# Keys of a transformer block projected in two passes of four heads, residual rows added by TensorE

**Profiler page.** How to read it: one execution, slowest core, us unless ns; L and a number is a source line. 1 busy time by engine, 2 the same in 40 slices (tenths; PEclk the granted TensorE clock), 3 DMA queues, 4 the chain that set the end, 5 groups by cost and what they waited for, 6 DMA issues and landing times.

```text
span 679.5 us, 7336 instructions; the slowest of 8 cores (670.7 to 679.5 us)
## 1 busy us (share of the span) xinstructions
PE 560.8 (83%) x2614; PEld 252.9 (37%) x2614; DVE 158.0 (23%) x269; ACT 123.7 (18%) x196; POOL 21.6 (3%) x31
## 2 busy tenths in 40 slices
PE   3999999899999999539999999996656765666566
PEld 3888873233248677312333233321212211211112
DVE  3644449646622100203111100111001000000000
ACT  4434412332313121202211111110001000000000
POOL 0100002301020000000000000000000000000000
PEclk9999999898999999668888888888999889999998
DMA  8999959999999999999999999999999999998996
GB/s 241 287 345 317 336 196 298 328 341 312 284 332 336 321 341 338 322 324 312 339 342 315 338 339 319 342 334 324 337 333 332 334 333 314 334 330 291 310 352 232
DMA packets 56836, 216.30 MB, mean 318 GB/s; under 512 B 3488, under 2 KB 3616, under 8 KB 56736
## 3 DMA queue, kind: packets, MB, share of 16 engines
q1 hardware_dynamic: 56576, 215.23, 96.3%
q10 hardware_dynamic: 224, 0.59, 0.4%
HBM read 215.29 MB, written 0.52 MB: 318 GB/s over the span
## 4 chain that ended last, share of the span: by engine, by line
PE 47%; DMA 35%; SPq 9%; DVE 5%; issue 3%; ACT 1%; DVEq 0%; ACTq 0%
PE bank L1233 20%; DMA w_raw<-in_w_down 20%; PE bank L1105 12%; SPq L506 9%; DMA w_raw<-in_w_gate 6%; DMA w_raw<-in_w_up 6%; PE bank L1310 2%; PE bank L1325 2%; PE bank L1311 2%; PE bank L1312 2%; PE bank L1259 2%; DMA resid<-in_x_own 1%; DMA w_raw<-in_w_k 1%; DVE rot_a L835 1%; DVE k_ssq L828 1%
## 5 line engine op out<-in xcount | busy, mean ns | idle before, releaser
L1233 PE MATMUL bank<-w_raw,fn 128*64 128x512 f32 x704 | 185.5, 681 | 28.8 <-DMA w_raw<-in_w_up 14.7
L1233 PE MATMUL bank<-w_raw,hid 128*64 128x512 f32 x344 | 86.2, 622 | 48.0 <-DMA w_raw<-in_w_down 48.0
L1233 PEld LDWEIGHTS bank<-w_raw,fn 128*64 128x64 f32 x704 | 55.7, 152 | 148.2 <-issue 147.6
L626 ACT ACTIVATE bottom<-bank 64x512 f32<-64x512 f32 x37 | 22.0, 594 | 302.7 <-PE bank L1233 288.3
L1233 PEld LDWEIGHTS bank<-w_raw,hid 128*64 128x64 f32 x344 | 25.5, 140 | 108.0 <-issue 107.9
L1233 PE MATMUL bank<-w_raw,own 128*64 128x512 f32 x256 | 63.0, 618 | 0.0
L1105 PE MATMUL bank<-wh,xh 128*128 128x512 f32 x128 | 50.4, 405 | 10.3 <-ACT wh L600 10.3
L1105 PE MATMUL bank<-w_lo,xh 128*128 128x512 f32 x128 | 49.3, 395 | 0.0
L1105 PE MATMUL bank<-wh,w_lo 128*128 128x512 f32 x128 | 48.7, 389 | 0.0
L1233 PE MATMUL bank<-w_raw,mix 128*64 128x512 f32 x128 | 33.7, 675 | 1.1 <-DVE mix L1056 1.1
L1031 DVE TENSOR_TENSOR resid<-bank,resid 64x512 f32<-64x512 f32 x7 | 4.8, 683 | 125.1 <-PE bank L1233 108.5
(11 more groups left out here) (145 smaller groups left out, 392.8 us busy)
## 6 DMA issues: line engine op xcount, KB each, us to landing
w_raw<-in_w_gate SPq DMA_DIRECT2D x44, 1024.0 KB, 19.4
w_raw<-in_w_up SPq DMA_DIRECT2D x44, 1024.0 KB, 21.5
w_raw<-in_w_down SPq DMA_DIRECT2D x43, 1024.0 KB, 12.6
w_raw<-in_w_in SPq DMA_DIRECT2D x32, 1024.0 KB, 22.0
w_raw<-in_w_out SPq DMA_DIRECT2D x16, 1024.0 KB, 18.7
w_raw<-in_w_v SPq DMA_DIRECT2D x8, 1024.0 KB, 17.7
w_raw<-in_w_k SPq DMA_DIRECT2D x7, 1024.0 KB, 22.5
w_raw<-in_x_rows SPq DMA_DIRECT2D x4, 1024.0 KB, 13.1
```

The costliest lines, as they stand in the source:

```text
L626: act.activation(bottom[:, n % 2, :], bank[OWN:P, BANK[b], :], ACT.Copy).then_inc(s_bottom, 1)
L1233: ins = pe.matmul(bank[rows, BANK[b], :], operand[:, skip + k, 0:OWN], w[:, kk * NB:(kk + 1) * NB], start=first and k < 2, stop=last and k ...
```

**Starting point.**

| | before |
|---|---|
| time, median of 3 runs | 685.6 us (685.24 to 686.32) |
| span of the profiled execution, slowest core (core 5) | 679.5 us |
| spans of the 8 cores | 670.7 to 679.5 us |
| PE / PEld / DVE / ACT / POOL busy | 83% / 37% / 23% / 18% / 3% |
| bytes moved by the core's DMA engines | 216.30 MB, mean 318 GB/s |
| chain that ended last | PE 47%, DMA 35%, SPq 9%, DVE 5%, issue 3%, ACT 1% |

**Task.**

```python
xn = rms_norm(x, attn_norm_w)                      # x: 512 tokens x 2048, float32
q, k, v, gate_b, gate_c, hc = split(xn @ w_in)     # six column groups of 1024
q = rope(rms_norm(q, q_norm_w)); k = rope(rms_norm(k, k_norm_w))   # 8 heads x 2 halves of 64
p = softmax(mask(q @ k.T / 8))                     # chunk-causal mask, chunks of 64 tokens
attn = (p[half 0] - lam * p[half 1]) @ v           # 8 heads, value width 128
attn = rms_norm(attn, subln_w) * (1 - lam_init)
conv = gate_b * causal_conv3(gate_c * hc)
h = x + concat(attn, conv) @ w_out                 # the residual rows are x itself
fn = rms_norm(h, ffn_norm_w)
out = h + (silu(fn @ w_gate) * (fn @ w_up)) @ w_down    # D_FF = 5632
```

**Change tried.** The keys are projected in two passes of four heads each, over 4 PSUM banks. The first pass makes the high part of each x tile in a region of its own (`xh`, 32 KB per partition) and the low part in the place of the T unit; both are kept for the second pass. The Q and B units are used between the passes and the C and H units behind them; scores and softmax of heads 0 to 3 run in the second pass. GpSimd adds the squares of x. The ring of places goes from 14 to 10, the four places of `xh` become free for units as the second pass ends with each group. The last group of four x tiles is worked bank by bank in each pass. The load of `x_own` (64x2048 float32) is gone: one matmul of an identity with the raw X unit starts each bank of P and O. P3 moves to the end of the x part, and the keys' weights are read as blocks of `w_in`. The two edge accumulations share a bank.

The diff, cut to its core:

```diff
-STREAM = "T0 K0 K1 T1 K2 K3 T2 K4 K5 T3 K6 K7"
-BEFORE_X = [f"{b}.{m}" for b in ("Q0", "Q1", "C0", "H0", "C1", "H1", "B0", "B1") for m in range(KT // UK)]
-X_PART = "X0 V0 X1 V1 P0.0 P0.1 V2 P1.0 P1.1 X2 V3 P2.0 P2.1 V4 P3.0 P3.1 X3 V5 V6 V7"
+STREAM = "T0 K0.0 T1 K0.1 T2 K0.2 T3 K0.3"
+BETWEEN = [f"{b}.{m}" for b in ("Q0", "Q1", "B0", "B1") for m in range(KT // UK)]
+SECOND = [f"K1.{m}" for m in range(KT // UK)]
+GATES = [f"{b}.{m}" for b in ("C0", "H0", "C1", "H1") for m in range(KT // UK)]
+X_PART = "X0 V0 X1 V1 P0.0 P0.1 V2 P1.0 P1.1 X2 V3 P2.0 P2.1 X3 V4 V5 V6 V7 P3.0 P3.1"
 AFTER_X = [f"O{b}.{m}" for b in range(DB) for m in range(2)]
 AFTER_X += [f"{w}{j}.{m}" for j in range(FB) for w in "GU" for m in range(KT // UK)]
 AFTER_X += [f"D{b}.{m}" for b in range(DB) for m in range(FT // UK)]
-ORDER = STREAM.split() + BEFORE_X + X_PART.split() + AFTER_X
+ORDER = STREAM.split() + BETWEEN + SECOND + GATES + X_PART.split() + AFTER_X
 UNIT_OF = {name: u for u, name in enumerate(ORDER)}
 UNITS = len(ORDER)
...
+GROUP = KT - UK
+CONV_BEHIND = {1: ["P0.0", "P0.1"], 2: ["P1.0", "P1.1"], 3: ["P2.0", "P2.1"], PAIRS - 1: ["P3.0", "P3.1"]}
...
+STEPS = [([f"T{m}", f"K0.{m}"], [f"K0.{m}"], 11.0) for m in range(KT // UK)]
+STEPS += [([name], [name], 1.75) for name in BETWEEN]
+STEPS += [([name], [name, f"T{m}"], 12.6) for m, name in enumerate(SECOND)]
+STEPS += [([name], [name], 3.4) for name in GATES]
...
+BLOCKS = ["Q0", "Q1", "B0", "B1", "C0", "H0", "C1", "H1"] + [f"O{b}" for b in range(DB)]
...
-BANK = {"Q0": 0, "Q1": 1, "C0": 0, "H0": 1, "C1": 0, "H1": 1, "B0": 0, "B1": 1}
-EDGE_BANK = {"C": 2, "H": 3}
+BANK = {"Q0": 4, "Q1": 5, "B0": 4, "B1": 5, "C0": 0, "H0": 1, "C1": 0, "H1": 1}
+EDGE_BANKS = (2, 3)
...
-RING = 14
+RING = 10
+ROWS_HI_FROM = DONE["C1.3"]
+AFTER_KEYS, AFTER_PROBS = DONE["H0.2"], DONE["C1.0"]
+END = len(STEPS)
+PLACES = [("ring", n, 0, END) for n in range(RING)]
+PLACES += [("rot", 0, 0, DONE["K0.2"]), ("rot", 1, 0, DONE["B1.3"])]
+PLACES += [("kt", 0, 0, DONE["Q1.3"]), ("kt", 1, 0, DONE["C0.2"])]
+PLACES += [("qq", 0, 0, DONE["K0.3"]), ("qq", 1, 0, DONE["Q0.3"])]
+PLACES += [("cv", 0, 0, DONE["K0.3"]), ("cv", 1, 0, DONE["O0.1"])]
+PLACES += [("xh", g, DONE[f"T{g}"], END) for g in range(KT // UK)]
+PLACES += [("res", 0, DONE["K0.1"], END)]
+PLACES += [("khi", 0, DONE["K1.3"], ROWS_HI_FROM), ("khi", 1, DONE["C0.1"], END)]
+PLACES += [("kt", n, AFTER_KEYS, END) for n in range(2)]
+PLACES += [("qq", n, AFTER_PROBS, DONE["U0.3"]) for n in range(2)]
+PLACES += [("khi", 0, DONE["X3"], END)]
+PLACES += [("rot", n, DONE["X3"], END) for n in range(2)]
...
+SCORE_AT = {("K1", 3): 0, ("K1", 5): 1, ("H0.1", 0): 2, ("H0.2", 0): 3}
+PROBS_TURN_AT = {("K1", 6): 0, ("K1", 8): 1, ("H0.3", 0): 2, ("C1.0", 1): 3}
+KEY_TURN_AT = {("B0.1", 0): 0, ("B0.1", 1): 1, ("B0.2", 0): 2, ("B0.2", 1): 3,
+               ("C0.3", 0): 4, ("C0.3", 1): 5, ("H0.0", 0): 6, ("H0.0", 1): 7}
+X_SUM_AT = ("Q0.0", 1)
+Q_TURN_AT, EDGE_FACTOR_AT = ("K1", 1), ("K1", 9)
+B_TURN_AT = {("K1", 0): 0, ("K1", 2): 1}
+GATED_TURN_AT = {("C1.2", 0): 0}
+OWN_ROWS_AT = {("H1.2", 0): 0, ("H1.3", 0): 1}
+OWN_ROWS_BEHIND_X = {3: 2, 5: 3}
...
-    wh = [at(f"wh{n}", khi + 6 * n * K, [P, 2 * NB], F32R) for n in range(3)]
-    xh = [at(f"xh{n}", khi + (6 * n + 4) * K, [P, SEQ], F32R) for n in range(3)]
+    wh = [at(f"wh{n}", khi + 2 * n * K, [P, NB], F32R) for n in range(UK)]
+    xh = [at(f"xh{k}", xh_area + 2 * k * K, [P, SEQ], F32R) for k in range(KT)]
...
+            def add_squares(k):
+                pool.wait_ge(s_sq, k + 1)
+                if k == 0:
+                    pool.tensor_copy(acc[:, :], sq[:, :]).then_inc(s_acc, 1)
+                else:
+                    pool.wait_ge(s_acc, k)
+                    pool.tensor_tensor(acc[:, :], acc[:, :], sq[:, :], ALU.add).then_inc(s_acc, 1)
+            for k in range(KT):
+                add_squares(k)
...
+            def key_hi(b, k):
+                wait_tile(act, f"K{b}.{k // UK}", k)
+                if b > 0 or k >= UK:
+                    tile_used(act, b if k >= UK else b - 1, (k - UK) % KT)
+                act.activation(wh[k % UK][:, :], key_w(b, k), ACT.Copy).then_inc(s_whi, 1)
+
             def stream(k):
+                wait_tile(act, f"T{k // UK}", k)
+                act.activation(xh[k][:, :], turned_x(k), ACT.Copy, scale=norm_col(k)).then_inc(s_xhi, 1)
+                key_hi(0, k)
...
+            key_hi(1, 0)
+            key_hi(1, 1)
+            copy_bottom("B1")
+            key_hi(1, 2)
+            key_hi(1, 3)
             act.wait_ge(s_qturn, 1)
+            for k in range(4, 7):
+                key_hi(1, k)
             exp(0, 0)
             exp(0, 1)
+            key_hi(1, 7)
+            key_hi(1, 8)
             exp(1, 0)
             exp(1, 1)
+            act.activation(warm[:, :], ones_col[:, :], ACT.Sqrt).then_inc(s_warm, 1)
+            for k in range(9, KT):
+                key_hi(1, k)
+            for n in range(ST, 2 * ST):
+                k_square(n)
+            k_root(1)
+            act.wait_ge(s_warm, 2)
+            act.activation(warm[:, :], ones_col[:, :], ACT.Exp).then_inc(s_warm, 1)
+            for h in range(4, 8):
+                k_out(h)
+            copy_bottom("C0")
             exp(2, 0)
             exp(2, 1)
+            copy_bottom("H0")
+            edge_out(0)
             exp(3, 0)
             exp(3, 1)
-            copy_bottom("H1")
-            edge_out("H1")
+            a_round(0)
             a_round(1)
+            copy_bottom("C1")
...
-                    act.dma_start(resid[:, :], x_own).then_inc(s_resid, 16)
...
+            def key_lo(b, k):
+                dve.wait_ge(s_whi, KT * b + k + 1)
+                dve.tensor_tensor(key_w(b, k, w_lo), key_w(b, k), wh[k % UK][:, :].bitcast(F32), ALU.subtract).then_inc(s_wlo, 1)
             def stream(k):
+                wait_tile(dve, f"T{k // UK}", k)
+                dve.tensor_scalar(own[:, k, :], turned_x(k)[:, 0:OWN], norm_col(k), None, ALU.mult).then_inc(s_own, 1)
+                dve.tensor_scalar(halo[:, k, HALO:2 * HALO], turned_x(k)[:, OWN:OWN + HALO], norm_col(k), None,
+                                  ALU.mult).then_inc(s_halo, 1)
+                key_lo(0, k)
                 dve.wait_ge(s_xhi, k + 1)
                 dve.wait_ge(s_sq, k + 1)
                 dve.wait_ge(s_own, k + 1)
+                dve.wait_ge(s_halo, k + 1)
                 dve.scalar_tensor_tensor(out=turned_x(k, w_lo), in0=turned_x(k), scalar=norm_col(k),
-                                         in1=xh[k % 3][:, :].bitcast(F32), op0=ALU.mult, op1=ALU.subtract).then_inc(s_xlo, 1)
-                if k == 0:
-                    dve.tensor_copy(acc[:, :], sq[:, :]).then_inc(s_acc, 1)
-                else:
-                    dve.wait_ge(s_acc, k)
-                    dve.tensor_tensor(acc[:, :], acc[:, :], sq[:, :], ALU.add).then_inc(s_acc, 1)
+                                         in1=xh[k][:, :].bitcast(F32), op0=ALU.mult, op1=ALU.subtract).then_inc(s_xlo, 1)
             dve.wait_ge(s_cols, 16)
...
             def rows_rest(p):
                 dve.wait_ge(s_rhi, p + 1)
+                if p % 2 == 0:
+                    dve.wait_ge(s_rown, p // 2 + 1)
...
-                add_resid(f"O{b}", b)
+                add_bottom(resid[:, b * NB:(b + 1) * NB], f"O{b}")
...
+            def key_matmuls(b, k, n, parts):
+                kinds = [(wh[k % UK], xh[k]), (key_w(b, k, w_lo), xh[k]), (wh[k % UK], turned_x(k, w_lo))]
+                for j in parts:
+                    w, xs = kinds[j]
+                    ins = pe.matmul(bank[:, n, :], xs[:, n * P:(n + 1) * P], w[:, :], start=k == 0 and j == 0,
+                                    stop=k == KT - 1 and j == 2)
+                return ins
+            def key_ready(b, k, part):
+                if part == 0:
+                    pe.wait_ge(s_xhi, k + 1)
+                    pe.wait_ge(s_whi, KT * b + k + 1)
+                elif part == 1:
+                    pe.wait_ge(s_wlo, KT * b + k + 1)
+                else:
+                    pe.wait_ge(s_xlo, k + 1)
+            def key_pass(b):
+                for k in range(GROUP):
+                    if b == 1:
+                        side("K1", k)
+                    if k == 0:
+                        for part in range(3):
+                            key_ready(b, k, part)
+                            for n in range(ST):
+                                if b == 1 and part == 0:
+                                    pe.wait_ge(s_kfree, n + 1)
+                                ins = key_matmuls(b, k, n, [part])
+                    else:
+                        for part in range(3):
+                            key_ready(b, k, part)
+                        for n in range(ST):
+                            ins = key_matmuls(b, k, n, range(3))
+                    ins.then_inc(s_used if k % UK == UK - 1 else s_ktile, 1)
+                for n in range(ST):
+                    if b == 1:
```

(149 more changed lines are left out.)

357 lines of the change are left out of this document (148 added, 209 removed).

**After the run.** Change in run time: +1.8%.

| | before | after |
|---|---|---|
| time, median | 685.4 us (685.2 to 686.3) | 698.5 us (697.3 to 699.0) |
| ratio, 95% interval | | 1.0177 (1.0159 to 1.0195): slower, by less than 2% |
| span of the profiled execution, slowest core | 679.5 us (core 5) | 696.6 us (core 0) |
| bytes moved by that core's DMA engines | 216.30 MB | 215.77 MB |
| POOL busy | 21.6 us | 45.8 us |

The account below looks back on a forecast made before the run. The prediction took the kernel to be bound by its loads, at 332 GB/s. Pauses won, bytes saved and a deduction gave 12.0 + 1.6 - 3.5 = 10 us off 685.4 us: 675.5 us, range 671 to 682.

Parts of the forecast that it names:

- Bound by loads, 12.0 us of pauses to be won: Loads bound the kernel, DMA full from 400 to 500 us; three slack 20 us stretches lacked 4.9 + 3.8 + 3.3 us.
- The prediction's own count: At 289 us, 89 units landed without pauses, against 64 to 66 used and 24 held: just the limit.
- 3.5 us off: Deduction from the gain for pauses at the end of the x part or in the second pass.
- TensorE's work up to the end of the x part is the same: Up to the end of the x part, TensorE's work was claimed unchanged, with again 24 places there.
- GpSimd takes the squares at 1.3 us a tile, under the 2.7 us of 12 matmuls, so the first pass stays TensorE's: First key pass: GpSimd's 1.3 us a tile, behind 0.6 us of ScalarE, stays under TensorE's 2.7 us.
- The bytes saved: Dropping 0.52 MB of residual rows was to save 1.6 us of loading at 332 GB/s.
- The strongest way to the other side: Second pass waits for softmax or splits; x part ends 15 us later, full places stop loads: 690 us; slower given 0.10.
- a gain of 10 us: Whole kernel: the predicted net saving, 12.0 + 1.6 - 3.5 = 10 us; faster given 0.85.

**Why the prediction was wrong.**

The cause of the 13 us is this: the change makes TensorE late, by 14 us at the last tile of x that the attention is taken through (284.9 against 270.8 us, medians of the cores), and the loads can run ahead of TensorE only by the places there are. At 300 us core 5 had 83.8 units landed after the change and 88.7 before; 4.9 units at about 3.2 us (1.05 MB at 330 GB/s) are 15.6 us, less 1.6 us for the bytes that the change saves: 14.0 us, against 13.3 us between that core's spans and 13.0 us between the medians. From there to 600 us the loads are busy all the time in both kernels (332 GB/s before and 330 after, core 5), and nothing is won back.

Two runs from opposite sides bear this out. Taking two of TensorE's delays out of the kernel after (squares of x on VectorE, two transposes of the softmax one step later) brought that last tile from 284.9 to 273.1 us and the time from 698.5 to 689.8 us. Adding 64 key matmuls to the kernel before, and nothing else, made its last tile 11.6 us later and took the time to 698.1 us. There the loads stopped in the key stage (92 GB/s from 100 to 120 us) and not at the end of the x part, so that run shows that a delay of TensorE ahead of a stop was paid in full there too, and says nothing of the stop at the end of the x part.

Point by point:

- *Bound by loads, 12.0 us of pauses to be won.* The bound is right: 329 GB/s at a full DMA share from 400 to 500 us. The pauses from 80 to 120 us (8.7 of the 12.0 us) did go, as said. But the pauses went elsewhere, to 120 to 160 us and to 260 to 300 us, and grew from 12.0 to 23.5 us on the slowest core. This is the failed step: a pause was taken for time that a better order gives back, with nothing set against it for a later TensorE. Even with TensorE nearly back in time (last tile at 273.1 us; counting in the 3.6 us of P3's matmuls, which the change moved behind that tile, an estimated 273.1 - 270.8 + 3.6 = 5.9 us late) core 5 had 88.4 units landed at 300 us, no more than the 88.7 of the kernel before. The prediction's own count, 89 units against 64 to 66 used and 24 places, said that there was no room at the end of the x part, and so that any delay of TensorE would be paid; it took 3.5 us off for it instead of asking what TensorE's delay would be.
- *TensorE's work up to the end of the x part is the same.* This is the other half of the failed step, a delay put at nothing, and it missed three terms. The four matmuls for the residual rows take 4.3 us; with the rows loaded again the last tile came 4.5 us sooner (280.4 us), and the time fell by 1.7 us to 696.8 us, hardly clear of noise, since 0.52 MB came back. The waits for the softmax grew to 7.7 us, where the kernel before had none: two transposes moved one step later, with the squares already on VectorE, took 8.1 us off the last tile and 5.2 us off the time. The third is the first pass, in the next point. These terms add up to more than the 14 us, for the 16 matmuls of P3 (3.60 us) no longer lie ahead of that tile, and two waits of the kernel before (3.1 and 1.1 us) are gone.
- *GpSimd takes the squares at 1.3 us a tile, under the 2.7 us of 12 matmuls, so the first pass stays TensorE's.* The sum looked at GpSimd alone. Its add took 1.55 us, and beside it VectorE's low part of x went from 0.745 to 1.315 us on average. TensorE waited 6.0 us for it, at a lower clock afterwards (0.50 from 53 to 58 us), and the pass took 55.7 us instead of the 43.6 us of its matmuls. The move did not even unload VectorE: one tile of x took it 2.60 us with the adds on GpSimd, and 2.32 us with the adds on VectorE again. There the low part took 0.774 us, the last tile came 3.7 us sooner, and the time was 695.0 us, a fall of 3.5 us that lies within the intervals. The Trainium skill (SBUF — State Buffer, Who interferes with whom) states that a VectorE instruction with two inputs in SBUF contends with a GpSimd instruction that reads SBUF; its summary adds that the second to issue blocks until the first has finished. The trace agrees for this operation: a split begun at 25.18 us, behind an add begun at 24.73 us, ended at 26.96 us, 0.55 us behind the end of that add, and took 1.78 us instead of 0.745.
- *The bytes saved.* 1.6 us for 0.52 MB fits the accounts above; no run measured it by itself.
- *The strongest way to the other side*, that waits for softmax or splits make the x part 15 us late and the time 690 us, was the mechanism that came about, with the right size of delay (14 us) and too small a time (698.5 us): it was still reckoned against a gain of 10 us that such a delay does not leave standing. The outcomes without a gain had been given 0.15 in all (0.05 for the same time, 0.10 for slower).

That the split of x is kept over both passes was the other suspect, since it fills places. With most of these places freed behind the first pass (the second pass then reads the wrong tiles of x, with the same matmuls) the kernel took 698.8 us, as the kernel after does (698.5). So the want of places in the second pass moves the pauses and does not set their sum.

Left open: with the squares on VectorE and the two transposes later, the kernel still takes 1.0053 (1.0020 to 1.0086) of the time before. Part of this seems to go with the clock. In its profiled execution two cores had a granted clock of 0.90; on the slower of them the last tile ended at 278.6 us and 85.5 units had landed at 300 us, against 271.9 us and 88.4 units on core 5 (0.99). Its two executions with 0.98 or more on every core took 686.1 and 687.6 us, against 685.9 us for the kernel before beside it. No run tells apart what remains. The two units of P3, used only behind the x part, were not tried by themselves, and neither was the new order with TensorE fully in time.

**What to carry to other kernels.**

Where a stream of loads runs a fixed number of places ahead of its user, find the last point at which the places are all full. Time that the user lost before that point was paid about one for one here, in both orders of the units (11.6 us later cost 12.2 us in the old order; 11.8 us sooner gave back 8.7 us in the new one), and the pauses of the loads ahead of it were not a gain that could be booked. So count first what a change puts on the user (small matmuls, waits at transposes) and only then the pauses. And before work moves from VectorE to GpSimd, look at what VectorE does beside it: the 0.72 us add that left VectorE made its other work on a tile so much longer that the tile took 0.28 us more.

**What the runs showed of the hardware.**

With the squares on VectorE, a single wait of TensorE of 2.7 us was followed by a granted clock of 0.66 over the next 5 us (core 5). The worst such stretch of the kernel after is 53 to 58 us of core 0, behind waits of 1.4 and 1.8 us with three matmuls between them: 0.50, that is 1.2 GHz throughout. Key matmuls came 0.43 us apart there instead of 0.227 us. Not every short wait was followed by a fall: behind single waits of 1.38 us (at 24.5 us) and 1.44 us (at 39.8 us) on the same core the clock stayed at 1.00. With two waits of the softmax shortened by together 5.6 us the last tile of x therefore came 8 us sooner. The Trainium skill (TensorE: Matmul & The Clock Gate, HAM oscillation — how this bites in real kernels) tells of the same loss behind waits for loads that come once in every tile; the rows here show it behind single waits of this size.

Which operation of VectorE pays for an add on GpSimd changed within the pass. VectorE's multiply by a column on 128x64, which reads one tensor, took 0.51 us on average beside GpSimd's adds and 0.26 us with the adds on VectorE. When it began 0.44 us behind the start of a 1.67 us add it took 1.28 us and ended 0.05 us behind that add; the split of x, which began 0.23 us ahead of the same add, took 0.73 us. The split of the weights (two tensors, 128x512), which mostly began ahead of the add, kept its 0.68 us in all but one tile, where the add began 0.04 us ahead of it and it took 1.80 us.
